# Zero products beside the V rows of an expert layer, and the residual rows added on VectorE

**Profiler page.** How to read it: one execution, slowest core, us unless ns; L and a number is a source line. 1 busy time by engine, 2 the same in 40 slices (tenths; PEclk the granted TensorE clock), 3 DMA queues, 4 the chain that set the end, 5 groups by cost and what they waited for, 6 DMA issues and landing times.

```text
span 3245.6 us, 34182 instructions
## 1 busy us (share of the span) xinstructions
PE 2525.9 (78%) x11175; PEld 1000.8 (31%) x11175; DVE 2079.4 (64%) x5202; ACT 580.4 (18%) x1055; POOL 1993.5 (61%) x2128
## 2 busy tenths in 40 slices
PE   8995786688678899977967886678767886777655
PEld 4562351135123433323512242223322251221111
DVE  1246776776776466547567776776677676776653
ACT  2211111211121111112111211221112111211111
POOL 0015676767765366645576676776776676767775
PEclk9997997789887999977988888888887797678788
DMA  6079999999999999998899999999999999999998
GB/s 246 27 248 400 374 391 396 402 381 397 409 388 378 349 395 400 378 397 325 318 408 403 378 391 408 408 394 378 407 408 373 373 402 397 395 390 377 410 409 323
DMA packets 350136, 1203.35 MB, mean 371 GB/s; under 512 B 37696, under 2 KB 54344, under 8 KB 347912
## 3 DMA queue, kind: packets, MB, share of 16 engines
q0 software_dynamic: 304128, 1107.43, 87.3%
q1 hardware_dynamic: 45832, 93.74, 7.8%
HBM read 1186.98 MB, written 14.15 MB: 370 GB/s over the span
## 4 chain that ended last, share of the span: by engine, by line
PE 36%; DMA 25%; POOL 13%; DVE 13%; issue 7%; DVEq 4%; ACT 2%; SPq 1%; ACTq 1%; POOLq 0%
DMA ring<-in_peer_u_dram,idx 16%; PE acc L1564 11%; DMA ring<-in_peer_v_dram,idx 7%; POOL ring L552 6%; DVE ring L1182 6%; POOL ring L541 6%; PE mx L1445 5%; PE acc L1254 4%; PE mx L1427 3%; PE mx L1269 3%; PE acc L1524 2%; PE h2p L1499 2%; DVEq L1086 2%; PE acc L1510 2%; PE mx L1384 1%
## 5 line engine op out<-in xcount | busy, mean ns | idle before, releaser
L1182 DVE SCALAR_TENSOR_TENSOR ring<-ring,h2p 128x1024 f32<-128x1024 f32 x1056 | 1281.3, 1216 | 591.2 <-DMA ring<-in_peer_u_dram,idx 500.6
L1564 PE MATMUL acc<-ring,wk 128*32 128x512 f32 x4224 | 1253.4, 725 | 515.8 <-DMA ring<-in_peer_v_dram,idx 465.9
L541 POOL DMA_INDIRECT ring<-in_peer_u_dram,idx x1056 | 996.9, 944 | 699.6 <-DVE ring L1182 249.4
L552 POOL DMA_INDIRECT ring<-in_peer_v_dram,idx x1056 | 994.4, 942 | 533.1 <-issue 276.0
L1564 PEld LDWEIGHTS acc<-ring,wk 128*32 128x32 f32 x4224 | 253.7, 123 | 1353.6 <-issue 1266.7
L1445 PEld LDWEIGHTS mx<-reg,weights 128*128 128x128 f32 x1792 | 208.5, 195 | 56.9 <-issue 56.9
L1445 PE MATMUL mx<-reg,weights 128*128 128x128 f32 x1792 | 220.6, 282 | 1.1 <-DVEq L1065 0.7
L1524 PE MATMUL acc<-xt,ident 32*32 32x512 f32 x132 | 99.6, 895 | 98.7 <-DVEq L1151 98.7
L758 ACT ACTIVATE gl<-dots 128x16 f32<-128x16 f32 x66 | 14.2, 216 | 890.1 <-DVEq L1185 890.0
L1269 PE MATMUL mx<-weights,reg 128*128 128x512 f32 (+1 forms) x288 | 129.6, 595 | 3.2 <-ACTq L592 3.2
L1427 PE MATMUL mx<-weights,reg 128*128 128x512 f32 (+1 forms) x256 | 125.3, 643 | 0.0
(11 more groups left out here) (288 smaller groups left out, 2254.3 us busy)
## 6 DMA issues: line engine op xcount, KB each, us to landing
weights<-in_w_in_dram SPq DMA_DIRECT2D x10, 2048.0 KB, 18.0
ring<-in_peer_u_dram,idx POOLq DMA_INDIRECT x1056, 8.1
ring<-in_peer_v_dram,idx POOLq DMA_INDIRECT x1056
weights<-in_peer_w_q_dram SPq DMA_DIRECT2D x8, 2048.0 KB, 23.0
ring<-in_peer_w_q_dram SPq DMA_DIRECT2D x8, 1024.0 KB, 5.5
weights<-in_w_out_dram SPq DMA_DIRECT2D x2, 4096.0 KB, 23.6
xt<-in_x_prompt_dram SPq DMA_DIRECT2D x8, 512.0 KB, 6.8
ring<-in_w_out_dram SPq DMA_DIRECT2D x2, 2048.0 KB, 15.3
```

The lines of the kernel that those rows point to most:

```text
L541: pool.indirect_dma_start(ring[:, n % NU, :], None, u_d, bass.IndirectOffsetOnAxis(ap=idx[:, g % 4, k:k + 1], axis=0)).then_inc(u_in[n % N ...
L552: pool.indirect_dma_start(ring[:, NU + n % NV, :], None, v_d, bass.IndirectOffsetOnAxis(ap=idx[:, g % 4, k:k + 1], axis=0)).then_inc(v_in[ ...
L1182: V.scalar_tensor_tensor(ring[:, n % NU, :], ring[:, n % NU, :], 1.0, h2p[:, :], ALU.mult, ALU.mult, accum_out=dots[:, (g + 1) % 2, k:k + ...
L1564: last = T.matmul(acc[j:j + SUB, cols], wk[:, g % 2, i, :], ring[:, NU + (TOPK * g + i) % NV, cols], start=not own and g % 2 == 0 and i == ...
```

**Old kernel.**

| what | value |
|---|---|
| median of 3 runs | 3249.06 us (3236.43 to 3256.74) |
| profiled execution, its own time | 3248.33 us |
| its span | 3245.6 us |
| PE busy (matmul) | 2525.9 us, 78% |
| VectorE busy | 2079.4 us, 64% |
| GpSimd busy | 1993.5 us, 61% |
| ScalarE busy | 580.4 us, 18% |
| DMA | 1203.35 MB, mean 371 GB/s |
| mean granted clock of TensorE | 0.855 |

**Computes.**

```python
def layer(x, ...):
    h = rmsnorm(x, norm_mix_w)
    proj = h @ w_in
    ...
    x = x + jnp.concatenate([hm, hs], axis=-1) @ w_out      # mixing
    h2 = rmsnorm(x, norm_ffn_w)
    x = x + peer(h2, ...)
    ...
def peer(xb, w_q, sub_keys_1, sub_keys_2, expert_u, expert_v):
    q = (xb @ w_q).reshape(TB, PEER_HEADS, PEER_KEY_DIM)
    ...                                                     # top 16 of 128 x 128 keys for each head
    g = softmax(top)
    u = jnp.take(expert_u, idx, axis=0)
    a = gelu(einsum('thkd,td->thk', u, xb))
    ve = jnp.take(expert_v, idx, axis=0)
    return einsum('thk,thkd->td', g * a, ve)
...
y = rmsnorm(x, norm_final_w)
```

**Modification.** The x rows no longer enter the running sums as products with the identity (`begin_parts`); the first V products of a strip start the sum, and VectorE adds the finished strip to `xt` (`add_rows`, in place of a copy by ScalarE). The squares for the last norm move to a later slot. Ahead of each pair of V products from the second pair of a group on, TensorE multiplies a matrix of zeros with the identity, repeated to 512 columns, twice (`keep_awake`), and adds it to the running sums, except where the mixing table `steps` has a step in one of the two slots. The table of tile 3 changes by a slot or so.

```diff
--- before.py
+++ after.py
@@ -96,7 +96,7 @@
     if m == 2:
         return 78 + r * 120 // 100
     if m == 3:
-        return 206 + r * 85 // 100 if r < 51 else 262 + (r - 51) * 60 // 100
+        return 206 + r * 85 // 100 if r < 51 else 263 + (r - 51) * 56 // 100
     if m == 4:
         return 390 + r * 60 // 100
     if m == SAMPLE:
@@ -239,6 +239,7 @@
         rept = sb("rept", [P, SUB])
         dmask = sb("dmask", [P, P])
         ones = sb("ones", [P, 1])
+        zeros = sb("zeros", [P, SUB])
         wmask = sb("wmask", [P, 2 * P])
         iota_i = sb("iota_i", [P, TOPK], I32)
         iota = sb("iota", [P, TOPK])
@@ -514,7 +515,7 @@
         @block.gpsimd
         def _(pool):
 
-            for t, v in ((ident, 0.0), (triu, 1.0), (dmask, 0.0), (ones, 1.0), (wmask, 0.0), (ea, 0.0)):
+            for t, v in ((ident, 0.0), (triu, 1.0), (dmask, 0.0), (ones, 1.0), (zeros, 0.0), (wmask, 0.0), (ea, 0.0)):
                 pool.memset(t[:], v)
             pool.iota(iota_i[:, :], [[1, TOPK]], base=0, channel_multiplier=0)
             pool.drain()
@@ -760,8 +761,7 @@
 
             def gather_parts(q):
 
-                m, s = q // 4, q % 4
-                r = slice(s * SUB, (s + 1) * SUB)
+                s = q % 4
                 other = slice((s + 2) % 4 * SUB, (s + 2) % 4 * SUB + SUB)
                 act.wait_ge(v_free, 2 * TOPK * (q + 1))
                 if q == 0:
@@ -769,9 +769,11 @@
                     act.wait_ge(proj_out[1], 16 * (FIRST - 1))
                 S.copy(part[other, :], acc[other, :])
                 act.drain().then_inc(part_ready, 1)
-                act.wait_ge(sub_ready, q + 1)
-                S.copy(xt[m % 2][r, :], acc[r, :])
-                act.drain().then_inc(sub_out, 1)
+
+            def square_rows(q):
+
+                m, s = q // 4, q % 4
+                act.wait_ge(sub_out, q + 1)
                 if s == 3 or m == SAMPLE:
                     n = rows_of(m)
                     if m > 0:
@@ -801,6 +803,8 @@
                     t = TOPK * g + k
                     if k == 0 and g > 0 and g % 2 == 0:
                         gather_parts(g // 2 - 1)
+                    if k == 7 and g > 0 and g % 8 == 0:
+                        square_rows(g // 2 - 1)
                     if g < 0 and k in LAST_ACT:
                         chunk_copy(FIRST - 1, LAST_ACT[k])
                     if k == 8 and g + 1 < GROUPS:
@@ -829,6 +833,7 @@
                     if t == window(TILES) + 2:
                         copy_state_out(2)
             gather_parts(GROUPS // 2 - 1)
+            square_rows(GROUPS // 2 - 1)
 
 
         @block.vector
@@ -1150,6 +1155,14 @@
                 V.tensor_tensor(wk[:, g % 2, :, :], bc(rept[:, :].unsqueeze(1), P, TOPK, SUB), bc(coef[:, g % 2, :].unsqueeze(2), P, TOPK, SUB), ALU.mult)
                 dve.drain().then_inc(wk_ready, 1)
 
+            def add_rows(q):
+
+                m, s = q // 4, q % 4
+                r = slice(s * SUB, (s + 1) * SUB)
+                dve.wait_ge(sub_ready, q + 1)
+                V.tensor_tensor(xt[m % 2][r, :], xt[m % 2][r, :], acc[r, :], ALU.add)
+                dve.drain().then_inc(sub_out, 1)
+
             def finish(m):
 
                 n = rows_of(m)
@@ -1185,7 +1198,9 @@
                         dve.drain().then_inc(dots_done, 1)
                     if k == 1 and g >= 0:
                         weigh(g)
-                    if k == 5 and g == 8 * SAMPLE:
+                    if k == 6 and g > 0 and g % 2 == 0:
+                        add_rows(g // 2 - 1)
+                    if k == 14 and g == 8 * SAMPLE:
                         finish(SAMPLE - 1)
                     if g < 0:
                         if k <= 10:
@@ -1216,6 +1231,7 @@
                     if t == project_at(AT_S, 1, 1) + 1:
                         chunk_copy_sample()
             weigh(GROUPS - 1)
+            add_rows(GROUPS // 2 - 1)
             finish(SAMPLE)
 
 
@@ -1512,16 +1528,17 @@
 
             def begin_parts(q):
 
-                m, s = q // 4, q % 4
-                r = slice(s * SUB, (s + 1) * SUB)
                 if q >= 2:
                     pe.wait_ge(sub_out, q - 1)
                 elif q == 0:
                     pe.wait_ge(chunk_act, 3 * FIRST)
                     pe.wait_ge(chunk_dve, 3 * FIRST)
+
+            def keep_awake(j):
+
                 for half in range(2):
-                    cols = slice(half * 512, half * 512 + 512)
-                    T.matmul(acc[r, cols], ident[r, r], xt[m % 2][r, cols], start=True, stop=False)
+                    T.matmul(acc[j:j + SUB, half * 512:half * 512 + 512].rearrange("p (b t) -> p b t", b=4), zeros[:, :],
+                             ident[:, :].unsqueeze(1).broadcast_to([P, 4, P]), start=False, stop=False)
 
             pe.wait_ge(const_ready, 1)
             transpose_nmw()
@@ -1554,6 +1571,8 @@
                             pe.wait_ge(wk_ready, g + 1)
                             if g % 2 == 0:
                                 begin_parts(g // 2)
+                        if k > 1 and not any(a in steps for a in (t - 1, t)):
+                            keep_awake(g // 2 % 4 * SUB)
                         for n in (t - 1, t):
                             pe.wait_ge(v_in[n % NV], 16 * (n // NV + 1))
                         for half in range(2):
@@ -1562,7 +1581,7 @@
                                 own = i % 2 == 0
                                 j = (g // 2 + (0 if own else 2)) % 4 * SUB
                                 last = T.matmul(acc[j:j + SUB, cols], wk[:, g % 2, i, :], ring[:, NU + (TOPK * g + i) % NV, cols],
-                                                start=not own and g % 2 == 0 and i == 1, stop=not own and g % 2 == 1 and i == TOPK - 1)
+                                                start=g % 2 == 0 and i < 2, stop=not own and g % 2 == 1 and i == TOPK - 1)
                                 if half:
                                     last.then_inc(v_free, 1)
                     for s, i, m in steps.get(t, ()):
```

**Estimate beforehand.** The prediction took TensorE, the DMA queues and VectorE as each near full in the gather stage, with TensorE without idle time beside the projection. Its terms: 3249 + 60 - 25 - 20 + 10 = 3274 us, range 3220 to 3320.

**Outcome.** The kernel now needs 0.88% more time.

The changed kernel took 3276.41 us (median of 10 runs, 3264.01 to 3291.57), the kernel before 3245.66 us (10 runs, 3236.43 to 3260.62): ratio 1.0088, 95% interval 1.0062 to 1.0113. Ratios are the recorded ones, with their intervals; they differ a little from the quotient of the two medians (here 1.0095). The profiled execution spans 3268.6 us, 23 us more than before's.

What follows compares the result with a forecast made beforehand.

Steps and rivals of the forecast that it cites:

- The stretch of the projection: Slots 288 to 390, projection beside V rows: TensorE full, 44 of 51 pairs get zero products, stretch grows some 60 us.
- the 1.8 that was counted: Slots 288 to 390: four more matmul instructions in a row cost each affected pair 1.8 us on a full engine.
- the idle time: Slots 288 to 390: only about 10 us of idle time was left on TensorE to absorb added work.
- The missing x products: 33 places ahead of the V rows: 99.6 us of x products go, perhaps a fourth shows, saving 25 us.
- The higher clock: Where the clock is low: work filling the waits keeps it higher, saving 20 us, limited by the DMA floor.
- zero products that are in the way and VectorE's additions: Where rows have landed: VectorE's 33 additions and zero products hold them up, costing some 10 us.
- near full: Gather stage: TensorE, the DMA queues and VectorE each run near full, 1,056 row pairs at about 2.8 us each.

**Why the prediction was right in its sum, and wrong in two of its terms.**

The main cause, stated outright: the change is 0.9% slower because it puts two zero products ahead of 45 pairs of V rows in a stretch of seven groups of 16 slots (288 to 399) where TensorE is already busy for 322 of 361 us, on V products and on the projection of later tiles. With those 45 alone added to the old kernel it took 3292 us against 3254 (38 us between the medians, recorded ratio 1.0143); with those 45 alone taken from the new kernel it took 3235 us (0.9952), faster than the old one, and the stretch, 404 us in the new kernel, was back at 360 us, with VectorE's additions in place. The forecast was 3274 us, with a chance of 0.42 for within 1%; 3276 was measured, 0.9% slower. Point by point:

- *The stretch of the projection is bound by TensorE, and zero products there lengthen it by some 60 us.* The mechanism is right, the size is not: the stretch grew from 361 to 404 us, by 43. A pair of slots in its full part grew by 1.71 us, close to the 1.8 that was counted, and there were 45 of them, not 44. The step that was mis-sized is the idle time. It was put at about 10 us; the rows that it went by show the fullest part. From the first V product of group 18 to that of group 25 the old kernel's TensorE was busy for 322.1 of 361.1 us, so it had 39 us of idle time; in the new kernel 16 us are left (404.2 - 388.1). 45 pairs of 1.71 us are 77 us; less the 23 us of idle time that they filled, and the 6 us of x products that went away, that is 48, near the 43 measured. The last 5 us are not accounted for. The 6 us of x products did not show as time of their own: with the x rows moved and no zero products the stretch took 363.4 us, 50 of them idle.
- *The missing x products give 25 us.* The fourth of their 99.6 us of busy time was a guess, and the size came out: without any zero product, with the x rows added on VectorE, the kernel took 3219 us, ratio 0.9917 (0.9884 to 0.9950), which is 27 us of 3254 (the two medians lie 35 us apart). That kernel also had the later squares, no copy by ScalarE and the moved table of tile 3, so that the x products are the likely cause of the gain but were not taken alone. VectorE's busy time rose from 2079 to 2121 us in it; what that cost is already in the 27 us.
- *The higher clock gives 20 us, zero products that are in the way and VectorE's additions cost 10.* Together they were to save 10 us, and that is wrong in sign too. Zero products outside the projection, added to the old kernel, raised the mean clock from 0.855 to 0.911 and the time by 0.57% (0.30 to 0.83), 19 us (14 between the medians). Beside the moved x rows they made 3235 us out of 3219 (11 us by the two ratios). These are sums: what the clock gave and what the zero products cost were not measured apart. Where rows come as fast as the DMA brings them, as from 2650 to 3150 us (397 GB/s in the old kernel with these zero products and without them), the time by which a V product got shorter went to zero products and waits, as the pairs below show.

The last point can be read off pairs of V products in the two kernels with the x rows on VectorE. Without zero products (timeline of PE; the last field is the idle time ahead and what ended it):

```profile
1975.05 3.63 PE L1581 MATMUL acc<-ring,wk 128*32 128x512 f32 x8 [1.99 <-DMA ring<-in_peer_v_dram,idx]
1980.17 3.63 PE L1581 MATMUL acc<-ring,wk 128*32 128x512 f32 x8 [1.49 <-DMA ring<-in_peer_v_dram,idx]
```

With zero products outside the projection:

```profile
2010.85 1.91 PE L1583 MATMUL acc<-ring,wk 128*32 128x512 f32 x8 [0.41 <-DMA ring<-in_peer_v_dram,idx]
2012.57 1.88 PE L1540 MATMUL acc<-ident,zeros 128*32 128x512 f32 x4
2015.93 1.91 PE L1583 MATMUL acc<-ring,wk 128*32 128x512 f32 x8 [1.48 <-DMA ring<-in_peer_v_dram,idx]
```

At the lower level of the clock (1.2 GHz, a granted clock of 0.50 in both of the first two pairs) a pair's V products take 3.63 us, and the second pair waits 1.5; at the higher one (2.4 GHz, a granted clock of 1.00) they take 1.91 us, zeros take 1.88, and the wait is again 1.5. The pairs stand 5.12 and 5.08 us apart. The Trainium skill, in "TensorE: Matmul & The Clock Gate", section "HAM oscillation — how this bites in real kernels", counts time at the low clock as extra wall time, at half the throttled time. The two durations above agree with a halved clock; the wall time does not follow in these pairs, since the transfer ends last.

Where the zero products outside the projection lose their 11 to 19 us is only partly seen. One place is the last group, which gathers no more U rows, so V rows come faster. Without zero products, PE's timeline there is

```profile
3189.91 1.91 PE L1581 MATMUL acc<-ring,wk 128*32 128x512 f32 x8 [0.59 <-DMA ring<-in_peer_v_dram,idx]
3192.47 1.91 PE L1581 MATMUL acc<-ring,wk 128*32 128x512 f32 x8 [0.65 <-DMA ring<-in_peer_v_dram,idx]
3195.48 1.91 PE L1581 MATMUL acc<-ring,wk 128*32 128x512 f32 x8 [1.10 <-DMA ring<-in_peer_v_dram,idx]
```

and with them

```profile
3198.35 1.45 PE L1540 MATMUL acc<-ident,zeros 128*32 128x512 f32 x3
3199.22 0.62 PE L1583 MATMUL acc<-ring,wk 128*32 128x512 f32 x1
3199.64 0.59 PE L1540 MATMUL acc<-ident,zeros 128*32 128x512 f32 x1
3199.67 2.28 PE L1583 MATMUL acc<-ring,wk 128*32 128x512 f32 x7
3201.79 1.45 PE L1540 MATMUL acc<-ident,zeros 128*32 128x512 f32 x3
```

Pairs were 2.6 to 3.0 us apart with waits between; with zero products they follow every 3.44 us without a gap. Over seven pairs that is some 4 us at the very end of the kernel. The same shows in the old kernel, first as it was and then with zero products added outside the projection, from the first V product of the last group to the end (PE, PEld, DVE, ACT, POOL busy, granted clock, DMA share, GB/s):

```profile
3212.70:3245.60 32.90, 17.18 (x68) 4.00 (x68) 1.42 (x2) 4.73 (x6) 9.93 (x11) 0.89 0.55 200
```

```profile
3224.80:3261.70 36.90, 27.81 (x96) 7.38 (x96) 1.42 (x2) 4.73 (x6) 9.89 (x11) 0.93 0.52 191
```

The rest of the loss was not isolated, and the profiles do not agree on its place: the old kernel with these zero products lost 14 us in groups 0 to 13 and nothing in groups 14 to 64, the kernel with the x rows on VectorE lost 1 us in groups 0 to 13 and 7 in groups 14 to 64.

So the mechanism that decides is the forecast one, but that the sum came within 3 us is luck, because its errors cancelled: the projection's term was 17 us too high (60 against 43), and the terms of the clock and of the products in the way were together too low by 21 to 29 us (-10 against +11 to +19). With the measured terms the sum is 3246 + 43 - 27 + 11 to 19, that is 3273 to 3281 us.

The prediction also called TensorE, the DMA queues and VectorE each near full. Outside the projection that held for the DMA alone: in the two stretches that it read there TensorE was busy for 65 and 79 of 100 us and VectorE for 70 and 68, at a DMA share of 1.03 and 0.96.

**What to carry to other kernels.**

Work that is to fill an engine's waits has to be skipped wherever the engine has no waits, for whatever reason: here the skip rule knew one table of steps, and the projection wasn't in it. Count idle time over the whole stretch to be filled, from its first to its last item, not over its fullest part. And a faster clock on an engine that waits for transfers gave no time here; ask which arrival ends last before counting it as time.

**What was unexpected of the hardware.**

The granted clock rose from 0.77 to 0.90 in the stretch from 2650 to 3150 us of the old kernel with zero products added, and the throughput stayed at 397 GB/s; with the x rows on VectorE and no zero products it was 402 GB/s at a clock of 0.78. In the trace the first V product behind the zeros starts before the last of them (at 1221.87, the fourth zero instruction at 1222.29 us). The four zero instructions, which take 1.88 us by themselves from first start to last end, added 1.71 us to a pair.
